# A decoder block on eight cores: the middle stage's memory key norm, output norm, bias and branch16 stores are laid out anew

**Profiler page.** The page is one execution under the profiler, slowest core; times in us unless marked ns, Lnnn a source line. Parts: engine busy times, 40 slices in busy tenths (PEclk is TensorE's granted clock), DMA queues, the critical chain, the costliest instruction groups (busy, mean ns, idle before and its releaser), DMA issues. The chain is left out here.

```text
span 908.4 us, 12429 instructions; the slowest of 8 cores (899.5 to 908.4 us)
## 1 busy us (share of the span) xinstructions
PE 843.4 (93%) x4570; PEld 704.9 (78%) x4570; DVE 527.9 (58%) x946; ACT 446.7 (49%) x757; POOL 71.0 (8%) x89
## 2 busy tenths in 40 slices
PE   3899998999999999999888899969798999999998
PEld 2688976888888888888777666767676898989896
DVE  4684656526663477535465588466564674646463
ACT  3465346346554666553255454653463364535350
POOL 0000100003000111100233052010000000000000
PEclk9899999999999999999999799988999999999999
DMA  6866255363535433224376485858542255555551
GB/s 201 275 211 224 99 196 178 117 209 139 185 113 172 178 130 135 79 74 139 101 214 173 116 250 182 141 188 290 171 140 93 82 201 227 185 187 186 185 185 47
DMA packets 43499, 149.85 MB, mean 165 GB/s; under 512 B 9904, under 2 KB 10288, under 8 KB 33328
## 3 DMA queue, kind: packets, MB, share of 16 engines
q1 hardware_dynamic: 37392, 138.05, 47.1%
q10 hardware_dynamic: 6048, 11.01, 3.2%
HBM read 135.90 MB, written 13.14 MB: 164 GB/s over the span
## 5 line engine op out<-in xcount | busy, mean ns | idle before, releaser
L2188 DVE TENSOR_TENSOR fin_w_lo<-raw,fin_w_hi 128x2048 fp32r<-128x2048 f32 x42 | 95.8, 2291 | 62.2 <-ACT fin_w_hi L2102 62.2
L2102 ACT ACTIVATE fin_w_hi<-raw 128x2048 fp32r<-128x2048 f32 x42 | 79.9, 1909 | 45.2 <-PE fin_total L2499 29.3
L769 PE MATMUL ctx_acc<-ctx_w_hi,keep_a_hi 128*128 128x512 f32 x208 | 84.4, 406 | 15.0 <-DVE ctx_w_lo L620 12.2
L602 DVE TENSOR_TENSOR ctx_w_lo<-raw,ctx_w_hi 128x2048 fp32r<-128x2048 f32 x27 | 61.8, 2290 | 54.9 <-ACT ctx_w_hi L461 54.9
L769 PE MATMUL ctx_acc<-ctx_w_hi,keep_a_lo 128*128 128x512 f32 x208 | 83.7, 402 | 0.0
L769 PE MATMUL ctx_acc<-ctx_w_lo,keep_a_hi 128*128 128x512 f32 x208 | 83.6, 402 | 0.0
L769 PE MATMUL ctx_acc<-ctx_w_hi,ctx_a_hi 128*128 128x512 f32 x200 | 78.8, 394 | 3.1 <-DVE ctx_a_lo L593 3.1
L769 PE MATMUL ctx_acc<-ctx_w_hi,ctx_a_lo 128*128 128x512 f32 x200 | 78.8, 394 | 0.0
L769 PE MATMUL ctx_acc<-ctx_w_lo,ctx_a_hi 128*128 128x512 f32 x200 | 78.6, 393 | 0.0
L2476 PE MATMUL fin_acc<-fin_a_hi,fin_w_hi 128*128 128x256 f32 x240 | 68.0, 283 | 0.6 <-ACT fin_z L2166 0.6
L2476 PE MATMUL fin_acc<-fin_a_hi,fin_w_lo 128*128 128x256 f32 x240 | 67.9, 283 | 0.0
(11 more groups left out here) (312 smaller groups left out, 2017.2 us busy)
## 6 DMA issues: line engine op xcount, KB each, us to landing
raw<-in_w_in SPq DMA_DIRECT2D x36, 1024.0 KB, 6.0
raw<-in_w_ff SPq DMA_DIRECT2D x32, 1024.0 KB, 5.5
ctx_x_t<-in_x_t SPq DMA_DIRECT2D x16, 512.0 KB, 7.4
keep_y<-in_x_rows SPq DMA_DIRECT2D x16, 512.0 KB, 7.6
mix_m_w_raw<-in_w_mkv SPq DMA_DIRECT2D x14, 512.0 KB, 5.5
raw<-k_rows SPq DMA_DIRECT2D x23, 256.0 KB, 3.9
mix_v<-v_rows SPq DMA_DIRECT2D x20, 256.0 KB, 4.5
k_rows<-ctx_normed_out ACTq DMA_DIRECT2D x16, 256.0 KB, 2.3
```

The costliest lines, as they stand in the source:

```text
L602: dve.tensor_tensor(w_lo[c % 2][half], raw[:, half], w_hi[c % 2][half].bitcast(F32), ALU.subtract).then_inc(w_ready[half], 1)
L769: mm = pe.matmul(out, left, right, start=(k == 0 and j == 0), stop=(k == KT - 1 and j == 2))
L2102: act.activation(w_hi[:, c % 2, half], raw[:, half], ACT.Copy).then_inc(w_hi_ready[half], 1)
L2188: dve.tensor_tensor(w_lo[:, c % 2, half], raw[:, half], w_hi[:, c % 2, half].bitcast(F32), ALU.subtract).then_inc(w_ready[half], 1)
```

**Timings so far.**

| what | value |
|---|---|
| median of 3 runs | 909.65 us (907.65 to 925.09) |
| span of the profiled execution, slowest core | 908.4 us |
| spans of all cores in it | 899.5 to 908.4 us |
| PE busy | 843.4 us (93%) |
| DVE busy | 527.9 us (58%) |
| ACT busy | 446.7 us (49%) |
| mean DMA rate; highest of 40 slices | 165 GB/s; 290 GB/s |
| middle stage on core 5 | about 449 to 611 us |

**Computes.**

```python
def rms_norm(x, g):
    return x * rsqrt(mean(x * x, -1) + EPS) * g

h = rms_norm(x, norm1_g)
qa, ka, va, qh, fh, ih, gh = split(h @ w_in)            # 8 attention heads of 64, 4 recurrent heads of 128
# attention: three dilated windows, each 128 steps back, joined by their log-sum-exps
for window, dilation in ((128, 1), (512, 4), (2048, 16)):
    s = q @ k.T / sqrt(64) + bias                       # bias: -slope * distance, or -1e30 where not allowed
    o_b, lse_b = softmax(s) @ v, logsumexp(s)
ya = sum(softmax(lses)[b] * outs[b] for b in range(3))
# recurrence (HGRN2): S_t = diag(f_t) S_{t-1} + (1 - f_t) i_t^T ;  o_t = S_t^T q_t
yh = rms_norm(oh, hg_onorm_g) * silu(gh)                # "output norm"
x = x + concat(ya, yh) @ w_out
# cross-attention to 256 memory rows
km, vm = split(rms_norm(mem, mem_norm_g) @ w_mkv)
km = rms_norm(km by heads of 256, mk_norm_g)            # "memory key norm"
x = x + attention(rms_norm((rms_norm(x) @ w_mq)), km, vm) @ w_mo
x = x + square(relu(rms_norm(x) @ w_ff1)) @ w_ff2
```

**Modification.**

- The memory key norm is spread over four steps: squares, then copy and mean, then logarithm and exponential, then Newton step and scaling. The store comes behind them, two steps later than before.
- The recurrence has 17 steps for each chunk; ScalarE's logarithm and exponential of the output norm, and VectorE's part behind them, come one step later.
- The bias of dilation 1 (2 MB) is loaded in three transfers once dilation 4 is through: 1 MB into the value buffer of dilation 4, 0.75 MB into a buffer of its own, 0.25 MB into the bias buffer of dilation 4. The loads that use those buffers afterwards get a wait for the units that read the bias.
- The branch16 results are stored in four groups of eight transfers, each group when its four units are through, in place of eight transfers at the end.

```diff
 
 
 C = P
-STEPS = 16
+STEPS = 17
 OW = HD + 2
 UNITS = 48
 RECURRENCE_RATE = (1, 2)
...
         gains = keep["gains"]
         gain = sb("gain", [P, 1])
         half_of = sb("half_of", [P, 2])
-        bias1 = sb("bias1", [P, 3, 2, 2 * P])
+        bias1_late = sb("bias1_late", [P, 3, 2, 2 * P])
         mem_hi, mem_lo = keep["a_hi"], keep["a_lo"]
         m_w_raw = sb("m_w_raw", [P, 2, 2, BANK])
         m_w_hi, m_w_lo = (keep[what][:].rearrange("p (s k) c -> p s k c", s=2) for what in ("w_hi", "w_lo"))
...
         scaled = [q4[:, 2].rearrange("p k c -> p (k c)"), q4[:, 3].rearrange("p k c -> p (k c)"),
                   q16[:].rearrange("p r k c -> p (r k c)")]
         q1 = [q_t[:], q4[:, 0:2].rearrange("p r k c -> p (r k c)").rearrange("p (k c) -> p k c", k=4)]
+        bias1_early = v4[:].rearrange("p r k c -> p (r k c)").rearrange("p (e k) -> p e k", k=2 * P)
+        bias1_last = bias4[:].rearrange("p h c -> p (h c)")[:, 0:4 * P].rearrange("p (e k) -> p e k", k=2 * P)
         score = ps("score", [P, 2, BANK])
         pt = ps("pt", [P, BANK])
         o_acc = ps("o_acc", [P, BANK])
...
         gains_landed = ahead["gains"]
         gain_ready = sem("gain_ready")
         bias_landed = {16: sem("bias16_landed"), 4: ahead["bias4"]}
-        bias1_landed = [sem(f"bias1_landed{s}") for s in range(3)]
+        bias1_landed = [sem(f"bias1_landed{t}") for t in range(OWN_TILES)]
         mem_chain = sem("mem_chain")
         m_w_landed = [sem(f"m_w_landed{s}") for s in range(2)]
         m_w_hi_ready = sem("m_w_hi_ready")
...
                 sp.dma_start(v4[:, r % 2, 0], v_by_4[0:P, r]).then_inc(v4_landed[r % 2], 16)
                 sp.dma_start(v4[0:HD, r % 2, 1], v_by_4[P:, r]).then_inc(v4_landed[r % 2], 16)
 
-            def load_bias1(j):
-
-                if j >= 3:
-                    sp.wait_ge(score_read, place[32 + 2 * (j - 3) + 1] + 1)
-                sp.dma_start(bias1[:, j % 3], io["bias1"][:, j // 4, j % 4 * 2:j % 4 * 2 + 2]).then_inc(bias1_landed[j % 3], 16)
+            def load_bias1():
+
+                sp.wait_ge(pv_done, 16)
+                sp.wait_ge(score_read, place[15] + 1)
+                sp.dma_start(bias1_early, io["bias1"][:, 0]).then_inc(bias1_landed[0], 16)
+                sp.dma_start(bias1_late[:].rearrange("p j e k -> p (j e) k"), io["bias1"][:, 1, 0:6]).then_inc(bias1_landed[1], 16)
+                sp.dma_start(bias1_last, io["bias1"][:, 1, 6:8]).then_inc(bias1_landed[1], 16)
 
             def load_quarter(n):
 
...
                 if place[8] == s:
                     sp.dma_start(v1[:], io["v_rows"][(TILES - OWN_TILES - 1) * P:].rearrange("(t p) c -> p t c", p=P)
                                  ).then_inc(v1_landed, 16)
-                for j in range(8):
-                    if s == (place[20 + j] if j < 3 else place[32 + 2 * (j - 3) + 1] + 1):
-                        load_bias1(j)
+                if s == place[15] + 6:
+                    load_bias1()
                 for r in range(4):
                     if place[4 * r + 3] + 6 == s:
                         sp.wait_ge(sums_read, r + 1)
                         for half in range(2):
                             sp.dma_start(by_4[:, r, :, half], o4[half * HD:(half + 1) * HD, r]).then_inc(o4_stored, 16)
-                if place[31] + 6 == s:
-                    sp.wait_ge(sums16_read, 4)
-                    sp.wait_ge(weighed, 32)
-                    for h in range(HEADS):
-                        sp.dma_start(by_16[:, :, h], o16[h * 16:(h + 1) * 16]).then_inc(o16_stored, 16)
+                for g in range(4):
+                    if place[16 + 4 * g + 3] + 6 == s:
+                        sp.wait_ge(sums16_read, g + 1)
+                        sp.wait_ge(weighed, 16 + 4 * g + 4)
+                        for h in range(HEADS):
+                            sp.dma_start(by_16[:, 4 * g:4 * g + 4, h], o16[h * 16:(h + 1) * 16, 4 * g:4 * g + 4]
+                                         ).then_inc(o16_stored, 16)
                 if place[31] + 9 == s:
 
-                    sp.wait_ge(o16_stored, 16 * HEADS)
+                    sp.wait_ge(o16_stored, 4 * 16 * HEADS)
                     sp.wait_ge(o4_stored, 16 * 8)
                     for t in range(OWN_TILES):
+                        if t:
+                            sp.wait_ge(score_read, place[32 + HEADS - 1] + 1)
                         for i, what in enumerate(("branch16", "branch4")):
                             sp.dma_start(others[t][:, i].rearrange("p h e -> p (h e)"), io[what][t * P:(t + 1) * P]
                                          ).then_inc(others_landed[t], 16)
 
             sp.wait_ge(out_ready, OWN_TILES)
             for q in range(4):
+                if q == 3:
+                    sp.wait_ge(score_read, place[UNITS - 1] + 1)
                 sp.dma_start(quarter(raw, q), quarter(io["w_out"][0], q)).then_inc(ahead["panel"][q], 16)
             for t in range(OWN_TILES):
                 sp.wait_ge(others_landed[t], 32)
...
                     dve.wait_ge(m_w_hi_ready, 2 * (n - 2) + k + 1)
                     dve.tensor_tensor(m_w_lo[:, n % 2, k], m_w_raw[:, n % 2, k], m_w_hi[:, n % 2, k].bitcast(F32), ALU.subtract
                                       ).then_inc(m_w_ready, 1)
-                for e in sums_at(s, 2):
+                for e in sums_at(s, 4):
                     if e < 2 * MEM_TILES:
                         dve.wait_ge(key_mean_ready, e + 1)
                         dve.wait_ge(key_first, e + 1)
+                        dve.wait_ge(mem_read, e + 1)
                         newton(dve, mem_chain, 4 * e, key_rstd[:, e], key_mean[:, e], mem_scratch[:])
                         two = mem_out[:, e % 2].rearrange("p (h c) -> p h c", h=2)
                         dve.tensor_tensor(two, two, key_rstd[:, e].unsqueeze(2).broadcast_to([P, 2, MEM]), ALU.mult
                                           ).then_inc(mem_normed, 1)
-                for e in sums_at(s, 1):
+                for e in sums_at(s, 2):
                     if e < 2 * MEM_TILES:
-                        dve.wait_ge(mem_read, e + 1)
+                        dve.wait_ge(key_squared, 2 * e + 2)
                         dve.tensor_scalar(key_mean[:, e], key_sumsq[:, e], 1 / MEM, EPS, ALU.mult, ALU.add
                                           ).then_inc(key_mean_ready, 1)
 
...
                         dve.wait_ge(score_full, s + 1)
                     if x:
                         if x.dilation == 1:
-                            if x.i % 2 == 0:
-                                dve.wait_ge(bias1_landed[x.i // 2 % 3], 16 * (x.i // 6 + 1))
+                            if x.e == 0:
+                                dve.wait_ge(bias1_landed[x.t], 16 * (x.t + 1))
                         elif x.i == 0:
                             dve.wait_ge(bias_landed[x.dilation], 16)
 
                         dve.wait_ge(pt_full, max(x.u - 3, 0))
-                        bias = {16: bias16[:], 4: bias4[:, x.pair], 1: bias1[:, x.i // 2 % 3, x.i % 2]}[x.dilation]
+                        bias = bias16[:] if x.dilation == 16 else bias4[:, x.pair] if x.dilation == 4 else \
+                            bias1_early[:, x.e] if x.t == 0 else bias1_late[:, x.e // 2, x.e % 2] if x.e < 6 else \
+                            bias1_last[:, x.e - 6]
                         o = sums_of(x)
 
                         dve.memset(a_gate[:, x.p:x.p + 1], 0.0)
...
                         dve.tensor_reduce(ms[:, 0], squares, AX.X, ALU.add).then_inc(chain, 1)
                         dve.wait_ge(chain, u * 5 + 1)
                         dve.tensor_scalar(ms[:, 0], ms[:, 0], 1 / C, EPS, ALU.mult, ALU.add).then_inc(mean_ready, 1)
-                    if at == 15:
+                    if at == 16:
                         dve.wait_ge(rstd0, u + 1)
                         newton(dve, chain, u * 5 + 1, ms[:, 2], ms[:, 0], ms[:, 3])
                         dve.wait_ge(gated_ready, u + 1)
...
                     act.wait_ge(m_w_landed[n % 2], 16 * (n // 2))
                     act.wait_ge(mem_done, 4 * (n - 2) + 2 * (k + 1))
                     act.activation(m_w_hi[:, n % 2, k], m_w_raw[:, n % 2, k], ACT.Copy).then_inc(m_w_hi_ready, 1)
-                for e in sums_at(s, 3):
+                for e in sums_at(s, 5):
                     if e < 2 * MEM_TILES:
                         act.wait_ge(mem_normed, e + 1)
                         act.dma_start(mem_rows(e), mem_out[:, e % 2]).then_inc(mem_stored[e % 2], 16)
-                for e in sums_at(s, 2):
+                for e in sums_at(s, 3):
                     if e < 2 * MEM_TILES:
                         act.wait_ge(key_mean_ready, e + 1)
                         act.activation(key_log[:, e], key_mean[:, e], ACT.Ln).then_inc(key_log_ready, 1)
                         act.wait_ge(key_log_ready, e + 1)
                         act.activation(key_rstd[:, e], key_log[:, e], ACT.Exp, scale=-0.5).then_inc(key_first, 1)
```

(12 more changed lines are left out.)

**Forecast.** The prediction took chains of waits between engines in the middle stage to bound the kernel. Its terms, 3.5 + 2.5 + 3.2 + 0.5 - 1.5 - 0.5 = 7.7 us, gave 902 us, between 894.5 and 908.

**After the run.** Run time went down by 0.84%.

Over 22 runs each, the changed kernel takes 912.47 us in the median (898.05 to 980.7), and the kernel before 917.24 us (907.65 to 944.43). The ratio of the two is 0.9916, with a 95% interval of 0.9887 to 0.9945: 0.84% faster, or 7.7 us. This ratio, like those of the experiments, uses only the executions near the fastest of each kernel in which no group of four cores ran at a lower clock, so it is not the ratio of the two medians.

The account below looks back on a forecast made before the run.

Parts of the forecast that it names:

- a chain of waits: Middle stage: TensorE busiest but not full, 140.07 of 162 us; waits between engines set its end, and shortening them shortens the kernel.
- The key norm: Middle stage: spreading over four steps removes most of 4.2 us of VectorE and ScalarE waits; 3.5 us, other three norms 2.5.
- The output norm: Middle stage: the extra step removes a wait but ends the recurrence one step later; worth about 0.5 us.
- The bias: Dilation 1: bias ready long before gives back VectorE's stop of 4.49 us against 1.32 us, a gain of 3.2 us.
- The stores: Branch16 results: 32 stores instead of 8 take more of the SyncE queue, which mostly waits; a loss of 0.5 us.
- The 2 MB of bias in one go: Queues taken for about 7 us with key and value rows behind, asked for several steps ahead; a loss of 1.5 us.
- strongest way to the other side: Dilation 16: rows held up the full 7 us, TensorE at low clock takes some 5 us more; kernel ends at about 912.5 us.

**Why the prediction was right in its sum and wrong in its range.**

**The main cause.** The change makes the kernel 0.84% faster, and about 1.0% where no pair of cores is granted less clock in the last stage, because the memory key norm no longer makes ScalarE and VectorE wait for each other inside one step, and because nothing holds up the bias of dilation 1. The middle stage works through 48 attention units, 0 to 15 of dilation 4, 16 to 31 of dilation 16, 32 to 47 of dilation 1. With the key norm alone the kernel took 904.15 us beside 913.18 us, and the dilation 4 phase of the middle stage fell from 55.8 to 49.5 us in the mean of the cores. With the bias loaded ahead alone it took 907.0 us, and the dilation 1 phase fell from 32.3 to 26.5 us. The changed kernel has both gains (48.7 and 25.8 us) and loses 1.8 us in the mean in dilation 16, up to 5.7 us on a core that ends late, where the 2 MB of bias hold up value rows.

**Time and range.** The forecast was 902 us, 7.7 us under the 909.65 us known then, or a ratio of 0.9915; the measured ratio is 0.9916. The range of 894.5 to 908 us missed all the same: it was set around the median of three runs of before, while over 22 runs before takes 917.24 us and the changed kernel 912.47. The step that failed is the range: it has terms for the middle stage alone and puts the clock of the last stage at nothing, although the three runs known then already spanned 907.65 to 925.09 us. In 14 of 22 executions of the changed kernel a neighbouring pair of cores or more was granted a clock of 0.96 or less over the span; in the profiled one, that was 0.88 for most of the last stage, which took 309.4 us on such a core and 296.7 us on another (297.1 us on core 5 before the change, so the change itself leaves that stage as it was). The median of all 22 falls among these. The eight executions without such a pair took 898.05 to 902.68 us, inside the range and near the 902 us; the lower half of the times before the change has a median of 910.04 us. Why a pair gets less clock stays open.

**What bounds the stage.** That TensorE is busiest but not full, and a chain of waits sets the end, was right: without the waits TensorE does 137 instead of 83 products from 489 to 509 us, and the clock there goes from 0.74 to 1.00; over the whole dilation 4 phase it goes from 0.88 on one core to 0.97 on the other.

**The key norm, put at 6 us (3.5 for one norm and 2.5 for the other three).** The sum was near: 7.3 us alone. The split was wrong. Of the four norms, the first two fall in dilation 4 and give 3.0 us (14.1 to 11.1 us for units 8 to 11) and, with the second, 3.8 us (20.4 to 16.6 us for units 12 to 15); the other two fall in dilation 16 and give almost nothing in the end, 3.5 us in units 20 to 23, of which 3.3 us go again in units 24 to 27, where VectorE is busy for 13.41 of 13.70 us already before the change. Spreading a chain of waits helps only where the engine that receives the steps has idle time.

**The output norm, put at 0.5 us.** This term was too small. With it alone the kernel took 909.85 us beside 913.18 us, 3.2 us less with an interval of about 1.2 to 5.2 us. ScalarE's wait of 4.5 us for VectorE's mean (it ended at 514.64 us on core 5 of the old kernel) is gone, and units 16 to 19 of attention went from 12.4 to 9.7 us; but the whole of dilation 16 gained only 1.0 us in the mean, so the time bears out more than 0.5 us, but where it comes from is shown for a part only. The forecast read only the key norm's waits in that neighbourhood.

**The bias, put at 3.2 us.** The mechanism was right, the size low: alone 4.8 us. The forecast priced one stop of 4.49 us on core 5, where dilation 1 took 30.4 us; on cores 0, 2, 4 and 6 VectorE stopped twice, for 3.3 to 6.2 us each, and dilation 1 took 33.8 to 35.2 us, so there was more to win. One reading was off, without a share in the sum: the piece that VectorE waits for is the sixth, issued right behind the stores, and the issue at 582.95 us is the seventh. On core 5 before:

```profile
581.84 0.58 SPq L1173 DMA_DIRECT2D mix_bias<-in_bias  x1
```

**The stores, charged with 0.5 us.** This step had the wrong sign. With the results of dilation 16 stored in four groups and nothing else changed the kernel took 908.5 us beside 911.4 us, 3.8 us less, and dilation 1 fell to 26.4 us with the bias still in its eight pieces. Before, 2306 packets under 512 B went through the queues from 569 to 591 us, which moved 45 to 100 GB/s for several microseconds at nine tenths busy, and the bias took 7.5 us to land behind them. The Trainium skill, "DMA: Bandwidth & Descriptors", section "Specifications", gives 512 B as the least transfer for the full rate; the trace agrees, for the stores move rows of 66 elements (264 B), and once they are through the same queues move 190 to 346 GB/s. But the gain is the bias's own, taken a second way: beside the bias change it can't be counted again, and with the stores put back into the changed kernel the time was 903.42 us, a ratio of 0.9893 beside 0.9916 for the change.

**The 2 MB of bias in one go, charged with 1.5 us.** Right mechanism, too small. Value rows took 10.2 us to land instead of 4.5; TensorE waited 3.75 us for them on core 0, 2.2 to 3.0 us in all on cores 3, 4, 5 and 7, and on core 0 then ran for a while at the lower clock (0.50 from 525 to 529 us; a turn of 1.06 us for 0.60). Units 20 to 23 took 19.6 us on core 0 and 14.2 us on core 2, where the rows came almost in time: 5.4 us on the core that counts. That is the forecast's strongest way to the other side at a good part of its strength, not enough to turn the result. With the whole change but the bias loaded in eight pieces, one every two steps, those four units took 13.7 to 14.9 us on all cores and the kernel 898.86 us, a ratio of 0.9865.

**Where the rest went.** The four parts alone sum to 2.1% (0.8 + 0.35 + 0.53 + 0.42), some 19 us, and the whole gives 7.7, or about 9.3 where no pair of cores is at a lower clock. The overlap of bias and stores in dilation 1 takes about 4 us, the value rows 2 to 5 us by core. The rest was not isolated; units 24 to 27 take 17.8 us or more with the whole change and 17.0 us with the key norm alone, so the parts also meet where VectorE is full. So the exact sum of 7.7 us was luck, from errors that cancel: three gains too small, one loss too small, one gain given back.

**What to carry to other kernels.**

Cost each part by the phase it falls in, and for a part that moves work to a later step, look at the idle time of the engine there: the same spreading gave 3 us for a norm where VectorE idled and nothing where it was 98% busy (13.41 of 13.70 us). Two repairs of one wait don't add up: ask of each what remains when the other is made. A big load that is not urgent should go in pieces between the urgent ones of its queue, and small-packet stores in groups where a load that is soon needed stands behind them. And look at every core and every stage before a range is set: a stage that the change doesn't touch can move the median by more than the change.

**What the runs showed of the hardware.**

Eight stores with packets of 264 B, 0.54 MB in all, slowed 256 KB loads behind them to 7.5 us; with a quarter of each at a time they landed in 6.4 us (both medians), and that, with the queue free 1.5 us sooner, was enough to end a stall of 4.49 us. Behind 2 MB of loads in three transfers, which themselves took 8.5 to 12.4 us, 256 KB loads landed in 10.2 us instead of 4.5, and TensorE waited up to 3.75 us for them, while one core of the same execution waited 0.6 us only. After the wait of 3.75 us TensorE's granted clock fell from 1.00 to 0.50, and the four units around it took 5.4 us more than on the core that hardly waited. A neighbouring pair of cores at a granted clock of 0.88 from 599 to 880 us took 12.7 us longer for the last stage than a core at 0.97.
